# Attention scores in another order, part of VectorE's attention work moved to GpSimd, and projection matmuls between the last tiles

### What is the reference?

```python
q = q.reshape(B, S, 4, 2, 64)          # 4 heads, two maps of 64
def block(qi):                         # 128 queries
    s = einsum('bqhmd,bkhmd->bhmqk', qi, k) * 64 ** -0.5
    p = softmax(s, axis=-1)
    pd = p[:, :, 0] - lam * p[:, :, 1]
    return einsum('bhqk,bkhv->bqhv', pd, v)
o = rmsnorm(concat(blocks), subln_g) * (1 - lam_init)      # EPS 1e-6
x = x + g2 * (concat([o, rg]) @ w_out)
```

### What was edited?

- Scores: for each span the low matmuls of both maps are followed at once by the second map's stacked matmul. The first map's signal is given by its last low matmul, which now stands behind two of the stacked matmuls.
- The low parts of head 1's keys and of the queries and keys of heads 2 and 3 are subtracted on GpSimd instead of VectorE; head 1's queries are split before attention. Other tiles carry the splits.
- The coefficient of each tile's difference is made on GpSimd from VectorE's reciprocal of one sum. The outputs are no longer scaled by the first sum's reciprocal; the norm's epsilon is multiplied by the square of the sum instead (add_floor).
- Parts of the first projection chunk stand between the last tiles on TensorE (first_mix), and ScalarE and VectorE make their operands earlier.
- The last value projections (v_last) are spread over tiles 0 and 1.

The diff, without the declarations and renamings of semaphores:

```diff
@@ -60,9 +60,10 @@
 GROUP0 = [0] + [1 + 3 * t for t in range(9)]
 GROUPS = GROUP0[9]
 UNIT = LAT + 128
-MIX_ORDERS = ((0, 1, 2, 4, 5, 6, 7, 3), (4, 5, 6, 7, 0, 1, 2, 3), (4, 5, 6, 7, 0, 1, 2, 3))
+MIX_ORDERS = ((4, 5, 0, 1, 2, 6, 7, 3), (4, 5, 6, 7, 0, 1, 2, 3), (4, 5, 6, 7, 0, 1, 2, 3))
 MIX_ORDER = MIX_ORDERS[1]
-SPLIT_AT = {1: (1, 0), 3: (1, 1), 5: (2, 0), 7: (2, 1), 11: (3, 0), 13: (3, 1)}
+MIX_AT = {TILES - 1: (4, 5), TILES: (0, 1, 2), TILES + 1: (6, 7)}
+SPLIT_AT = {4: (1, 1), 8: (2, 0), 10: (2, 1), 17: (3, 0), 20: (3, 1)}
 LAM_INIT = 0.8 - 0.6 * math.exp(0.0)
 KEYS = T + 128
 GRID_W = 64
...
@@ -196,8 +197,9 @@
             ident = sb("ident", [P, P], F32, s)
             dl = sb("dl", [P, 4, DH], F32, s)
             nmx = sb("nmx", [P, 2, 2], F32, s)
-            sums = sb("sums", [P, 3, 2], F32, s)
-            rec = sb("rec", [P, 6, 2], F32, s)
+            sums = sb("sums", [P, TILES, 2], F32, s)
+            floor = sb("floor", [P, TILES], F32, s)
+            rec = sb("rec", [P, 3], F32, s)
             coef = sb("coef", [P, 3], F32, s)
             ss = sb("ss", [P, NH, 9], F32, s)
             lams = sb("lams", [P, 4], F32, s)
...
@@ -766,9 +769,31 @@
                     pool.dma_start(keys_of(hd)[r, m, LAT:UNIT], kcH[r, hd]).then_inc(qk_in, 16)
                     pool.dma_start(keys_of(hd)[to, m, LAT:UNIT], kcL[r, hd]).then_inc(qk_in, 16)
 
-            for hd in range(NH):
-                stack_queries(hd)
-                stack_keys(hd)
+            def low_part(hd, is_k):
+
+                e = hd + NH * is_k
+                pool.wait_ge(qk_hi, tile_hi(hd, is_k))
+                pool.tensor_tensor(qk_rest[:, e, CTX:T], x[:, e, CTX:T], qk_split[:].bitcast(F32),
+                                   ALU.subtract).then_inc(qk_lo, 1)
+
+            def coefficient(u):
+
+                r = u % 3
+                pool.wait_ge(coef_ready, 2 * u + 1)
+                pool.tensor_scalar(coef[:, r:r + 1], rec[:, r:r + 1], sums[:, u, 0:1], nlam[:, 0:1], ALU.mult,
+                                   ALU.mult).then_inc(coef_ready, 1)
+
+            stack_queries(0)
+            stack_keys(0)
+            pool.wait_ge(small_in, 3)
+            for u in range(TILES):
+                coefficient(u)
+                if u == 2:
+                    stack_queries(1)
+                elif u in SPLIT_AT:
+                    hd, is_k = SPLIT_AT[u]
+                    low_part(hd, is_k)
+                    (stack_keys if is_k else stack_queries)(hd)
             pool.wait_ge(o_rec, 1)
             for c in range(NC):
                 for hd in range(NH - 1):
...
@@ -1110,10 +1135,10 @@
                     pe.matmul(unit(u, m), x[r, hd, 0:P], x[r, hd + NH, 0:P], start=True, stop=True,
                               tile_position=(m * DH, 0)).then_inc(s_ready, 1)
 
-            def stacked_scores(u, m, begin):
+            def stacked_scores(u, m, begin, spans=range(3)):
 
                 hd, q = u // QT, u % QT
-                for p in range(3):
+                for p in spans:
                     mm = pe.matmul(ps[:, 3 * m + p, 0:CH], queries(hd)[:, m, (q - 1) * P:q * P],
                                    keys_of(hd)[:, m, p * CH:(p + 1) * CH], start=begin, stop=not begin)
                 return mm
...
@@ -1141,9 +1166,11 @@
                 pe.wait_ge(e_done, 2 * u)
                 for p in range(3):
                     mm = low_scores(u, 0, p, False)
+                    if p == 2:
+                        mm.then_inc(s_ready, 1)
                     low_scores(u, 1, p, True)
+                    mm = stacked_scores(u, 1, False, (p,))
                 mm.then_inc(s_ready, 1)
-                stacked_scores(u, 1, False).then_inc(s_ready, 1)
 
             def group(u, g):
 
...
@@ -1173,16 +1200,30 @@
                     if k == nk - 1:
                         m.then_inc(o_ready, 1)
 
+            def first_mix(f, ks, begin, end):
+                if begin:
+                    pe.wait_ge(raw_used[f], used_wo[f] + 2)
+                for k in ks:
+                    pe.wait_ge(mix_lo, mixed(0, k))
+                    m = three(ps[:, f * NC, 0:CH], wiH[:, f, k * P:(k + 1) * P], wiL[:, f, k * P:(k + 1) * P],
+                              hv(hH, 0, k), hv(hL, 0, k), begin and k == ks[0], end)
+                if end:
+                    m.then_inc(w_ready, 1)
+
             pe.wait_ge(m_ev, 6 + 48)
             pe.wait_ge(acst, N_ACST)
             pe.wait_ge(roped, 1)
-            pe.wait_ge(v_ev, 15)
+            pe.wait_ge(v_ev, 13)
             for u in range(TILES + 3):
+                if u == 1:
+                    pe.wait_ge(v_ev, 15)
                 if u < TILES:
                     scores(u)
-                if u == 1:
-                    for n in range(15, 18):
-                        v_last(n)
+                if u == 0:
+                    v_last(15)
+                elif u == 1:
+                    v_last(16)
+                    v_last(17)
                 elif u == 2:
                     pe.wait_ge(v_ev, 18)
                 for g in range(3):
...
@@ -1190,9 +1231,16 @@
                         group(u - 2, g)
                     if g < 2 and 0 <= u - 3 < TILES:
                         values(u - 3, g)
+                    if u == TILES + 1 and g < 2:
+                        first_mix(0, (4 + g,), g == 0, False)
                 if u == TILES:
                     for hd in range(NH - 1):
                         outputs(0, hd)
+                elif u == TILES + 1:
+                    first_mix(1, (4, 5), True, False)
+                    first_mix(0, (0, 1, 2), False, False)
+                elif u == TILES + 2:
+                    first_mix(1, (0, 1, 2), False, False)
 
             def out_chunk(i, c, between=None):
 
...
@@ -1209,19 +1257,8 @@
                         if between is not None:
                             between(f * KT + n)
 
-
-
-            def first_mix(f, ks, begin, end):
-                for k in ks:
-                    pe.wait_ge(mix_lo, mixed(0, k))
-                    m = three(ps[:, f * NC, 0:CH], wiH[:, f, k * P:(k + 1) * P], wiL[:, f, k * P:(k + 1) * P],
-                              hv(hH, 0, k), hv(hL, 0, k), begin and k == ks[0], end)
-                if end:
-                    m.then_inc(w_ready, 1)
-
             for f in range(2):
-                pe.wait_ge(raw_used[f], used_wo[f] + 2)
-                first_mix(f, MIX_ORDERS[0][:KT - 1], True, False)
+                first_mix(f, (6, 7), False, False)
             outputs(0, NH - 1)
             outputs(1, 0)
             outputs(1, 1)
...
@@ -1651,6 +1688,8 @@
                     qk_high(0, 1)
                     act.wait_ge(acst, N_ACST)
                     act.activation(kcH[:], kc[:], ACT.Copy).then_inc(qk_hi, 1)
+                elif n == 12:
+                    qk_high(1, 0)
                 if n == 6:
                     act.wait_ge(v_half, 1)
                     cast(wiH[:, 0], 2, used_in[2] + 2)
...
@@ -1659,7 +1698,7 @@
                     cast(wiH[:, 1], 3, used_in[3] + 2)
                 elif n == 13:
                     act.wait_ge(acst, N_ACST)
-                    act.wait_ge(lam_p, 1)
+                    act.wait_ge(small_in, 2)
                     act.activation(lams[:, 2:4], lams[:, 0:2], ACT.Exp).then_inc(lam_e, 1)
 
             def p_copy(u, g):
...
@@ -1675,27 +1714,29 @@
                 if u < TILES:
                     act.wait_ge(mx_ready, 2 * u + m + 1)
                     act.activation(by_bank(probs(u, m)) if u % QT else probs(u, m), unit(u, m), ACT.Exp,
-                                   bias=nmx[:, u % 2, m:m + 1], accum_out=sums[:, u % 3, m:m + 1]).then_inc(e_done, 1)
+                                   bias=nmx[:, u % 2, m:m + 1], accum_out=sums[:, u, m:m + 1]).then_inc(e_done, 1)
 
             def out_squares(u):
 
                 hd, t = u // QT, u % QT
                 act.wait_ge(o_ready, u + 1)
                 act.wait_ge(o_ss, u + 1)
-                act.activation(tmp[:, 3, 0:P], ps[:, 7, 0:P], ACT.Square, scale=rec[:, u % 6, 0:1],
+                act.activation(tmp[:, 3, 0:P], ps[:, 7, 0:P], ACT.Square,
                                accum_out=ss[:, hd, t:t + 1]).then_inc(o_ss, 1)
                 if u == QT:
                     act.wait_ge(outs, 48)
-                act.activation(attended(hd, t), ps[:, 7, 0:P], ACT.Copy, scale=rec[:, u % 6, 0:1]).then_inc(o_done, 1)
+                act.activation(attended(hd, t), ps[:, 7, 0:P], ACT.Copy).then_inc(o_done, 1)
 
             def roots_of_outputs(h0_, h1):
 
-                act.wait_ge(o_ss, 1 + h1 * 9)
-                act.activation(ss[:, h0_:h1], ss[:, h0_:h1], ACT.Sqrt, bias=eps[:, 0:1], scale=1.0 / P).then_inc(o_sd, 1)
+                act.wait_ge(o_floor, h1 // NH + 1)
+                act.activation(ss[:, h0_:h1], ss[:, h0_:h1], ACT.Sqrt, scale=1.0 / P).then_inc(o_sd, 1)
 
             def mix_high(c, k):
 
-                if (c, k) == (0, 0):
```

(62 more changed lines are left out.)

### What did one profiled run look like?

How to read it: one execution, slowest core, us unless ns; L and a number is a source line. 1 busy time by engine, 2 the same in 40 slices (tenths; PEclk the granted TensorE clock), 3 DMA queues, 4 the chain that set the end, 5 groups by cost and what they waited for, 6 DMA issues and landing times.

```text
span 2246.1 us, 34066 instructions
## 1 busy us (share of the span) xinstructions
PE 2166.9 (96%) x13144; PEld 2103.6 (94%) x13144; DVE 1552.5 (69%) x2580; ACT 834.0 (37%) x1503; POOL 47.2 (2%) x79
## 2 busy tenths in 40 slices
PE   5999999999999999999989989999999999999997
PEld 4989999999999999899977879899999999999996
DVE  6977777777878775675768874686454547756556
ACT  5622232334212143655267762353232323411122
POOL 0000000000000000000011030000000000000000
PEclk8999999999999999999999999999999999999999
DMA  7333333244534304011134011132122223521312
GB/s 293 134 106 126 114 110 130 96 132 144 183 113 156 141 19 160 19 38 38 51 89 122 22 41 38 57 115 82 65 75 71 74 72 112 175 98 54 117 33 85
DMA packets 86133, 219.03 MB, mean 98 GB/s; under 512 B 10624, under 2 KB 38144, under 8 KB 86016
## 3 DMA queue, kind: packets, MB, share of 16 engines
q1 hardware_dynamic: 82176, 208.52, 27.4%
q0 software_dynamic: 3840, 8.92, 1.8%
HBM read 172.56 MB, written 35.92 MB: 93 GB/s over the span
## 4 chain that ended last, share of the span: by engine, by line
PE 89%; DVE 7%; ACT 2%; issue 1%; DMA 1%; SPq 0%; DVEq 0%; ACTq 0%
PE ps L786 16%; PE ps L788 16%; PE ps L787 16%; PE ps L861 9%; PE ps L862 9%; PE ps L863 9%; PE ps L1041 7%; PE ps L1172 2%; DVE sb_nmx L2415 1%; PE ps L1023 1%; PE ps L1117 1%; DMA sb_stage<-in_w_mod 1%; PE ps L1158 1%; PE ps L1125 1%; ACT sb_pr L1677 1%
## 5 line engine op out<-in xcount | busy, mean ns | idle before, releaser
L786 PE MATMUL ps<-sb_hH,sb_wH 128*128 128x384 f32 x1664 | 563.3, 339 | 8.0 <-DVE sb_wL L1906 3.7
L787 PE MATMUL ps<-sb_hL,sb_wH 128*128 128x384 f32 x1664 | 557.9, 335 | 0.0
L788 PE MATMUL ps<-sb_hH,sb_wL 128*128 128x384 f32 x1664 | 557.7, 335 | 0.0
L786 PEld LDWEIGHTS ps<-sb_hH,sb_wH 128*128 128x128 f32 x1664 | 313.9, 189 | 15.2 <-DVE sb_wL L1906 4.4
L787 PEld LDWEIGHTS ps<-sb_hL,sb_wH 128*128 128x128 f32 x1664 | 313.7, 188 | 1.2 <-issue 0.3
L788 PEld LDWEIGHTS ps<-sb_hH,sb_wL 128*128 128x128 f32 x1664 | 313.7, 189 | 0.0
L2180 DVE SCALAR_TENSOR_TENSOR sb_x<-ps,sb_mod,sb_x 128x384 f32<-128x384 f32 (+2 forms) x384 | 186.3, 514 | 172.7 <-PE ps L788 167.4
L861 PE MATMUL ps<-sb_hH,sb_wH 128*128 128x384 f32 x704 | 236.1, 335 | 4.2 <-DVE sb_tmp L2040 3.9
L862 PE MATMUL ps<-sb_hL,sb_wH 128*128 128x384 f32 x704 | 235.9, 335 | 0.0
L863 PE MATMUL ps<-sb_hH,sb_wL 128*128 128x384 f32 x704 | 235.8, 335 | 0.0
L1326 ACT ACTIVATE sb_wH<-sb_wide 128x512 fp32r<-128x512 f32 x176 | 110.9, 633 | 228.8 <-DVE sb_wide L1924 223.7
(11 more groups left out here) (256 smaller groups left out, 3871.8 us busy)
## 6 DMA issues: line engine op xcount, KB each, us to landing
sb_raw<-in_w_gate SPq DMA_DIRECT2D x56, 512.0 KB, 3.6
sb_raw<-in_w_up SPq DMA_DIRECT2D x56, 512.0 KB, 3.5
sb_raw<-in_w_mod SPq DMA_DIRECT2D x56, 512.0 KB, 3.5
hidden<-sb_tmp SPq DMA_DIRECT2D x132, 192.0 KB, 2.1
sb_hid_raw<-hidden SPq DMA_DIRECT2D x40, 576.0 KB, 6.2
sb_raw<-in_w_dn SPq DMA_DIRECT2D x80, 256.0 KB, 2.7
sb_stage<-in_w_mod SPq DMA_DIRECT2D x4, 2048.0 KB, 15.7
sb_raw<-in_w_in SPq DMA_DIRECT2D x16, 512.0 KB, 3.6
```

What stands on the lines that cost most here:

```text
L786: pe.matmul(o, wH, xH, start=begin, stop=False)
L787: pe.matmul(o, wH, xL, start=False, stop=False)
L788: return pe.matmul(o, wL, xH, start=False, stop=end)
```

### What were the times without the change?

| quantity | value |
| --- | --- |
| median of 3 runs | 2250.62 us (2248.22 to 2699.86) |
| the profiled execution | 2247.88 us, span 2246.1 us |
| TensorE matmuls busy | 2166.9 us (96%) |
| VectorE busy | 1552.5 us (69%) |
| ScalarE busy | 834.0 us (37%) |
| GpSimd busy | 47.2 us (2%) |
| first and last start of a maximum (attention) | 1131.3 and 1317.1 us |
| share of the chain that ended last: TensorE, VectorE, ScalarE | 89%, 7%, 2% |

### What was expected?

The prediction took attention to be bound by a tile-to-tile loop through TensorE, VectorE's maxima and ScalarE. Its terms, +14 - 5 - 4 + 2 = +7 us on 2250, gave 2257 us, range 2240 to 2274.

### Did it help?

The kernel now needs 1.7% more time.

The changed kernel took 2287.27 us (median of 4 runs, 2284.94 to 2289.70), the kernel before beside it 2249.42 us: a ratio of 1.0172, 95% interval 1.0152 to 1.0192. It is slower by 38 us, and the trace is longer by 41.8 us. One of the four runs of the kernel before, at 2699.86 us, was in a slower state and stands outside the ratio; the median of its other three is 2248.22 us.

What follows compares the result with a forecast made beforehand.

Steps and rivals of the forecast that it cites:

- The loop through the tile: Attention: low scores, two maxima, second exponential, next low scores bound a tile at 5.01 us; relieving VectorE alone gives nothing.
- The price of the alternation: Score matmuls in attention: later first maximum and waiting stacked loads lengthen each tile 0.45 us, 32 times: +14 us.
- The prediction's way to a faster kernel: Score matmuls in attention: if the alternation overlaps almost fully, 0.1 us per tile, the time falls to about 2241 us.
- Six subtractions out of VectorE's attention: VectorE in attention: six subtractions of 1.22 us removed, 0.9 us of each taken to lengthen its tile: -5 us.
- GpSimd's lateness: GpSimd's queue in attention: eight transfers behind each key subtraction can make the next coefficient late: +2 us.
- Start and tail: Attention's start waits for 13 value tiles instead of 15; projection matmuls fill TensorE's tail gaps: together -4 us.

### Why was the prediction right or wrong?

The forecast was 2257 us with at most 2274; it came out at 2287.27 us, against 2249.42 us before. The direction (a little slower) and the place (the score matmuls' order) were right; the size was a fifth of what came.

**The main cause** is the alternating order. TensorE changes between stacked score matmuls, which use all 128 rows of its array, and low-score matmuls, which use 64 each. At every change the profile shows 0.19 us of idle time ahead of the next weight load and 0.19 us of load, so 0.37 us a step. Four such changes stand between the first low score of a tile and the signal for its first maximum, where there was none before. With the old order alone put back into the changed kernel it took 2244.02 us, 43 us less; with the new order alone put into the kernel before it took 2287.86 us, as much as with the whole change. In the traces the 41.8 us add up from 45.1 us for the order in attention, 3.9 us in the tail and 1.5 us ahead of the first difference (the last is absent with the old order put back, and is not explained), less 5.1 and 3.6 us that the other changes save in attention and at its start. The Trainium skill, TensorEngine Tiling (Array Packing), section Key Properties, says that changing the tiling mode drains TensorE; the traces agree, with 0.18 to 0.25 us of idle time at each change. A wait for a PSUM bank just written does not explain it: the low scores behind a stacked matmul write another bank than it did, and their loads waited as long.

**The loop through the tile: right.** The prediction said that a tile's 5.01 us are a loop (low scores, maxima, second exponential, next low scores), and that relieving VectorE would give nothing by itself. In the changed kernel with the old order put back, VectorE was rid of the coefficient and the subtractions, idled 0.48 us ahead of a tile's maxima, and the tile still took 4.97 us.

**The price of the alternation, 0.45 us a tile and 14 us in all: the step that failed.** It was 1.15 us a tile at full clock (6.12 against 4.97). The prediction saw the 0.25 us in front of a stacked load behind low scores; its upper end of a little over 0.8 us is two of those and two matmuls of 0.16 us ahead of the signal. It left out the way back: low scores behind a stacked matmul paid the same idle time. The order before never showed that turn by itself, since the low scores behind a stacked matmul waited for an exponential there. With the three stacked matmuls of the second map put ahead of the low scores and behind that wait, it stands alone:

```profile
1222.20 0.47 PEld L1150 LDWEIGHTS ps<-sb_kstack,sb_qk_rest 64*128 64x128 f32 x6 [0.25 <-issue]
```

Four steps of 0.37 us (1.49 us) replaced two of 0.16 us (0.32 us): +1.17 us, as the tile shows. About 0.75 us of it is the idle time of the four turns; the rest is mainly the two more matmuls ahead of the signal, which the prediction had. And a value near the middle of 0.3 to 0.8 us was taken although the 0.25 us was read from a row. The prediction's way to a faster kernel does not add up either: with 0.1 us a tile its own terms give about 2246 us and not 2241.

**The clock: not in the prediction.** Five intervals of the attention took 11.8 us more than 6.12 us each, at a granted clock that stood at half for part of the time. The difference of 45.1 us between the attention of the changed kernel (222.8 us) and of the same kernel with the old order (177.7 us) is these 11.8 us and 33.3 us of longer tiles otherwise. The clock fell behind thin stretches: between 1320 and 1324 TensorE was busy for 2.29 us of 4, and the next 4 us had a granted clock of 0.56. With the old order the clock of attention stayed at 1.00 from 1156 to 1318. A thin stretch does not always do it: in the tail of the kernel before TensorE was busy for 2.04 us of 4 (1328 to 1332) and kept 1.00. What decides it stays open. The Trainium skill, TensorE: Matmul & The Clock Gate, Part 1 (The HAM clock gate), has a gate that halves the clock after idling and gives it back after work; the three stretches are in line with that as far as they go, since TensorE was short of work ahead of them and not idle.

**Six subtractions out of VectorE's attention, -5 us: the size came, in part by luck.** With the old order put back, from the second difference to the last, attention took 170.0 us instead of 175.1 us. Four tiles with a subtraction took 5.9 us before and about 5.0 us then. But this run has all the other changes too: 0.9 us of the gain lie in the last five intervals, which hold no subtraction, and the interval with a subtraction in which a context tile's maxima stand did not get shorter (4.43 us before, 5.05 us then). No run took the subtractions away alone.

**GpSimd's lateness, +2 us: it was nothing.** A subtraction of 1,024 columns took 2.36 us there, under the 3 to 7 us estimated from multiplications of 128 columns, which had been read at 0.96 us each. Most of such a small operation does not grow with the columns: GpSimd's rows have 0.34 us for one column and, in its quickest stretches, 0.59 us for 128. Carried on in a line that is about 2.3 us for 1,024 columns, an estimate. No difference waited for its coefficient. The Trainium skill, GPSIMD Engine Reference, section 3.1 (Elementwise), puts such an operation with two inputs at about twice VectorE's time; here it was 2.36 against 1.22 us.

**Start and tail, -4 us: missed in the tail.** The start gave 3.6 us (7.7 us from the first to the second difference with the old order put back, 11.3 us before). The tail, behind the last difference, lost 4.9 us with the old order put back and 3.9 us in the changed kernel. The prediction looked at the norm chain of the last head; what came late was the norm of the three heads before it. Its multiplications stand on GpSimd behind the last coefficient, where they began 19.5 us ahead of the last difference before (1304.40 against 1323.86), and 1.1 us ahead of it now (1360.72 against 1361.79). GpSimd's first of them in the timeline of the kernel before:

```profile
1304.40 1.77 POOL L777 TENSOR_SCALAR sb_raw<-sb_raw,sb_ss 128x128 f32<-128x128 f32 x3 [85.15 <-DVE sb_ss L2462]
```

GpSimd in the changed kernel, with the last coefficient ahead of them:

```profile
1360.40 0.34 POOL L783 TENSOR_SCALAR sb_coef<-sb_rec,sb_sums,sb_nlam 128x1 f32<-128x1 f32 x1 [6.91 <-DVE sb_rec L2470]
1360.72 2.96 POOL L802 TENSOR_SCALAR sb_raw<-sb_raw,sb_ss 128x128 f32<-128x128 f32 x3
1363.66 4.68 POOL L802 TENSOR_SCALAR sb_v<-sb_v,sb_ss 128x128 f32<-128x128 f32 x6
```

TensorE in the changed kernel, whose transposes of these outputs (L1125) wait:

```profile
1362.01 0.49 PE L1185 MATMUL ps<-sb_ident,sb_pr 128*128 128x128 f32 x3
1363.73 0.55 PE L1125 MATMUL ps<-sb_ident,sb_raw 128*128 128x128 f32 x3 [1.23 <-POOL sb_raw L802]
1366.65 0.90 PE L1125 MATMUL ps<-sb_ident,sb_v 128*128 128x128 f32 x3 [2.37 <-POOL sb_v L802]
1368.39 0.90 PE L1125 MATMUL ps<-sb_ident,sb_v 128*128 128x128 f32 x3 [0.84 <-POOL sb_v L802]
```

TensorE waited 4.4 us for them (1.23, 2.37 and 0.84), and then ran at 0.50 of the clock from 1366 to 1370. With the nine multiplications of the first chunk moved ahead of the last two coefficients, on top of the old order, the kernel took 2237.60 us instead of 2244.02, and the tail was 2.7 us shorter than in the kernel before.

### What carries over to other kernels?

Before matmuls of different tile shapes are interleaved, count the changes of shape in both directions that stand ahead of the signal somebody waits for; a turn whose price is hidden behind another wait in the trace is not free elsewhere. When a row shows such a price, multiply it by the count instead of taking a value inside a range. Small work moved onto an idle engine's queue also moves all that stands behind it, so look at what the end of the stage wants from that queue.

### What did the runs show of the hardware?

A change between 128-row and 64-row matmuls cost 0.18 to 0.19 us of idle time in either direction when each group was one or two matmuls, and 0.24 to 0.25 us behind a group of three or six. Transposes over 128 rows behind six low scores waited 0.25 us as well (1222.92 in the run with the stacked matmuls first). At half clock the steps grew from 0.37 to 0.62 us (1324.84 to 1325.46 in the changed kernel). The same stretch shows the gaps of TensorE that came before the clock fell:

```profile
1321.82 0.55 PE L1185 MATMUL ps<-sb_ident,sb_pr 128*128 128x128 f32 x3 [0.36 <-ACT sb_pT L1709]
1323.72 0.55 PE L1185 MATMUL ps<-sb_ident,sb_pr 128*128 128x128 f32 x3 [1.35 <-DVE sb_pT L2482]
...
1324.84 0.69 PE L1150 MATMUL ps<-sb_kstack,sb_qk_rest 64*128 64x384 f32 x2
1325.46 0.69 PE L1142 MATMUL ps<-sb_kstack,sb_qstack 128*128 128x384 f32 x1
```

Two low matmuls of 64 rows each ran side by side in the time of one: six weight loads in 0.47 us, as three stacked ones. The alternation kept that, and lost by the changes between.
